# Inverse square roots by GpSimd's power operation in the projections and the first attention quarter, weight folds issued by item, first quarter reordered

## The edit

Every inverse square root of the first stage (`st_rstd`, `rope_rs`), of the first quarter's side work (`mini_rs`, `conv_rs`, `conv_r2`) and of attention blocks 0 to 2 (`att_rs`) moves from ScalarE to GpSimd, where `root` makes it of a multiply-add and a power of -0.5. The barrier is undone in part: SyncE and GpSimd no longer stand in it with their transfers, the wait for the shuffled rows moves to SyncE behind its first three loads, and GpSimd asks for the first two modulation weights before it. GpSimd's folds and loads get places in the table. The table is packed otherwise, the layer norm of a chunk goes tile by tile instead of all four tiles at once, and at the first item of a query block TensorE issues the side work or filler ahead of the value products, where it issued it behind.

```diff
...
@@ -90,49 +90,52 @@
     for i in range(4):
         put(3 + i, "S", 0, i)
         put(7 + i, "S", 1, i)
-        put(20 + i, "V", 0, i)
-        put(28 + i, "V", 1, i)
-    put(14, "Sx", 0)
-    put(16, "Sx", 1)
-    put(33, "norm")
-    put(38, "rs")
-    put(40, "mout")
-    put(50, "W")
-    put(51, "Wx")
-    for h, s in enumerate(range(27, 83, 7)):
-        put(s, "M", h)
-        put(s + 1, "Mx", h)
+        put(14 + i, "V", 0, i)
+        put(18 + i, "V", 1, i)
+    put(9, "Sx", 0)
+    put(12, "Sx", 1)
+    put(22, "norm")
+    put(26, "rs")
+    put(28, "mout")
+    put(34, "W")
+    put(35, "Wx")
+    for h in range(8):
+        put(25 + 6 * h, "M", h)
+        put(26 + 6 * h, "Mx", h)
     for c in range(5):
-        b = 36 + 40 * c if c < 4 else 196
+        b = 26 + 42 * c if c < 4 else 200
         if c < 4:
             for i in range(16):
                 put(b + 2 * i, "A", c, i // 4, i % 4, 4)
             for j in range(4):
                 put(b + 8 * j + 7, "Ax", c, j)
-            stats, rs, zn, th = b + 32, b + 35, b + 36, b + 38
-            zT, gap, r2, cT = b + 42, 5, b + 64, b + 70
+            stats, rs, zn, th, zT, gap, r2, cT = b + 32, b + 35, b + 36, b + 38, b + 45, 5, b + 68, b + 72
         else:
             for i in range(8):
                 put(b + 2 * i, "A", c, i // 2, i % 2, 2)
             for j in range(4):
                 put(b + 4 * j + 3, "Ax", c, j)
-            stats, rs, zn, th = b + 16, b + 19, b + 20, b + 27
-            zT, gap, r2, cT = b + 42, 4, b + 51, b + 54
+            stats, rs, zn, th, zT, gap, r2, cT = b + 16, b + 19, b + 20, b + 26, b + 34, 5, b + 45, b + 48
         put(stats, "st", c)
         put(rs, "crs", c)
-        put(zn, "zn", c)
         for t in range(conv_nt(c)):
-            put(th + t, "th", c, t)
-            put(th + t + 1, "z", c, t)
+            put(zn + 2 * t, "zn", c, t)
+            put(th + 2 * t, "th", c, t)
+            put(th + 2 * t + 2, "z", c, t)
             put(zT + gap * t, "zT", c, t)
             put(zT + gap * t + 1, "zTx", c, t)
-            put(zT + gap * t + 2, "pw", c, t)
-            put(zT + gap * t + 3, "hp", c, t)
-            step = 3 if c < 4 else 2
-            put(cT + step * t, "cT", c, t)
-            put(cT + step * t + 1, "cTx", c, t)
+            put(zT + gap * t + 3, "pw", c, t)
+            put(zT + gap * t + 4, "hp", c, t)
+            put(cT + 3 * t, "cT", c, t)
+            put(cT + 3 * t + 1, "cTx", c, t)
         put(r2, "r2", c)
         put(r2 + 1, "out", c)
+    for qb in range(3):
+        put(64 * qb + 67, "ars", qb)
+    for h in range(2, 8):
+        put(27 + 6 * (h - 2), "wl", h)
+    for i in range(30):
+        put(74 + 6 * i, "fold", i)
     return at
 
 
@@ -631,14 +634,9 @@
                 if q in OWNPOS:
                     e.wait_ge(S("pe_glu"), 2 * (GUNIT[(q, 3)] + 1))
 
-        def stage_end(e, me, k):
-            e.drain().then_inc(S("stage_" + me), 1)
-            for other in ENGS:
-                if other != me:
-                    e.wait_ge(S("stage_" + other), k)
-
-
-
+        def stage_wait(e, others):
+            for other in others:
+                e.wait_ge(S("stage_" + other), 1)
 
         def g_tiles(p):
             return 1 if p == HALO else 4
@@ -797,12 +795,17 @@
             for p in range(SPSH, NPOS):
                 for k in GS[p]:
                     shuffle(e, *k)
-            stage_end(e, "sp", 1)
+            stage_wait(e, ("pe", "dve", "act", "pool"))
 
             e.dma_start(out=ws, in_=ws_d).then_inc(S("ws_in"), 16)
+            e.dma_start(out=cbc, in_=cbc_d).then_inc(S("cbc_in"), 16)
             e.dma_start(out=gbc, in_=badag_d).then_inc(S("badag_in"), 16)
 
-            e.dma_start(out=cbc, in_=cbc_d).then_inc(S("cbc_in"), 16)
+            for b in range(2):
+                e.wait_ge(S(f"h_mv{b}"), HMV[NGP][b])
+            for v in G_SP:
+                e.wait_ge(S(f"h_sp{v}"), 256)
+            e.wait_ge(S("hx_mv"), 16 * 32)
             for i in range(30):
                 if i >= 2:
                     e.wait_ge(S("fold"), i - 1)
@@ -894,6 +897,48 @@
 
 
         def prog_pool(e):
+            own_n = [0]
+
+            def root(ap_in, ap_out, expo, scale):
+                e.tensor_scalar(out=ap_out, in0=ap_in, scalar1=scale, scalar2=EPS, op0=ALU.mult, op1=ALU.add).then_inc(S("pool_self"), 1)
+                own_n[0] += 1
+                e.wait_ge(S("pool_self"), own_n[0])
+                return e.tensor_tensor(out=ap_out, in0=ap_out, in1=expo, op=ALU.pow)
+
+            def half_power(n, k):
+                return vecs[:n, V_NH:V_NH + 1].broadcast_to([n, k])
+
+            def st_rstd(p):
+                n, k = g_rows(p), g_tiles(p)
+                e.wait_ge(S("st_mv"), p + 1)
+                root(mv[p % 2][:n, 0:k, 1], rstd[p % 2][:n, 0:k], half_power(n, k), 1.0).then_inc(S("st_rstd"), 1)
+
+            def rope_rs(r):
+                n = g_rows(RU[r][0])
+                e.wait_ge(S("rp_ms"), r + 1)
+                root(r_ms[r % 2][:n], r_ms[r % 2][:n], half_power(n, 8), 1.0 / 64.0).then_inc(S("rp_rstd"), 1)
+
+            def att_rs(qb):
+                e.wait_ge(S("at_ms"), qb + 1)
+                root(a_ms, a_ms, half_power(128, 8), 1.0 / 64.0).then_inc(S("at_rs"), 1)
+
+            def mini_rs():
+                e.wait_ge(S("mini_ms"), 1)
+                root(a_msx[0:8, 0:2], a_msx[0:8, 0:2], half_power(8, 2), 1.0 / 64.0).then_inc(S("mini_rs"), 1)
+
+            def conv_rs(c):
+                n, r0, nt = conv_rows(c), conv_qs(c)[0], conv_nt(c)
+                e.wait_ge(S("cv_mv"), c + 1)
+                if c >= 1:
+                    e.wait_ge(S("cv_b"), conv_base(c))
+                root(cmv[:n, r0:r0 + nt, 1], crs[:n, r0:r0 + nt], half_power(n, nt), 1.0).then_inc(S("cv_rs"), 1)
+
+            def conv_r2(c):
+                n, r0, nt = conv_rows(c), conv_qs(c)[0], conv_nt(c)
+                e.wait_ge(S("cv_ms"), conv_base(c) + nt)
+                rows = hms[:n, r0:r0 + nt, :].rearrange("p a b -> p (a b)")
+                root(rows, rows, half_power(n, 8 * nt), 1.0 / 64.0).then_inc(S("cv_r2"), 1)
+
             e.memset(Vx, 1.0).then_inc(S("vx_one"), 1)
             e.dma_start(out=ident, in_=ident_d).then_inc(S("id_in"), 16)
             for (i, part) in enumerate((0, 1)):
@@ -928,23 +973,23 @@
                     if h == 0:
                         tt.then_inc(S("rp_t2a"), 1)
                 tt.then_inc(S("rp_t2"), 1)
+                rope_rs(r)
                 e.wait_ge(S("rp_t2"), r + 1)
                 e.wait_ge(S("rp_t1"), r + 1)
                 e.tensor_tensor(out=r_t1[b][:n], in0=r_t1[b][:n], in1=r_t2[:n], op=ALU.add).then_inc(S("rp_add"), 1)
 
+            e.wait_ge(S("vecs_in"), 16)
+            st_rstd(0)
+            st_rstd(1)
             for p in range(NPOS):
+                if p + 2 < NPOS:
+                    st_rstd(p + 2)
                 for r in range(NRU):
                     if RPOS[r] == p:
                         rope_pool(r)
                 if 1 <= p <= SPSH:
                     for k in GS[p - 1]:
                         shuffle(e, *k)
-            for b in range(2):
-                e.wait_ge(S(f"h_mv{b}"), HMV[NGP][b])
-            for v in G_SP:
-                e.wait_ge(S(f"h_sp{v}"), 256)
-            e.wait_ge(S("hx_mv"), 16 * 32)
-            stage_end(e, "pool", 1)
 
 
             def cast_wup(i):
@@ -956,8 +1001,11 @@
                     e.wait_ge(S("pe_f"), USE[("md", h - 2)] + 1)
                 e.dma_start(out=wl[h % 2], in_=w_ada_d[MOD_LATE[h // 2]][:, :, (h % 2) * 512:(h % 2) * 512 + 512]).then_inc(S(f"wl_in{h % 2}"), 16)
 
+            e.wait_ge(S("xn_a"), NRM[NPOS - 1])
             load_wl(0)
             load_wl(1)
+            e.drain().then_inc(S("stage_pool"), 1)
+            stage_wait(e, ("pe", "dve", "act"))
             e.dma_start(out=pw2, in_=pw2_d).then_inc(S("pw2_in"), 16)
             fold = [0]
 
@@ -981,12 +1029,30 @@
                     e.tensor_tensor(out=stb[i % 2], in0=stg[i % 2], in1=gbc[:, 1, :], op=ALU.mult).then_inc(S("fold"), 1)
                 fold[0] += 1
 
-            for h in range(2, 8):
-                load_wl(h)
-            for i in range(30):
-                if i in (0, 6, 12, 18):
-                    cast_wup(i // 6)
-                fold_one()
+            folded, casts = [0], [0]
+
+            def folds(n):
+                for _ in range(n):
+                    if folded[0] in (0, 6, 12, 18) and casts[0] <= folded[0] // 6:
+                        cast_wup(folded[0] // 6)
+                        casts[0] += 1
+                    fold_one()
+                    folded[0] += 1
+
+            for s in range(256):
+                for (h,) in pieces("wl", s):
+                    load_wl(h)
+                for _ in pieces("rs", s):
+                    mini_rs()
+                for (c,) in pieces("crs", s):
+                    conv_rs(c)
+                for (c,) in pieces("r2", s):
```

(64 more changed lines are left out.)

## What the kernel has to compute

```python
u = adaln_modulate(x, shift1, scale1)                    # layer norm, then scale and shift from c
q, k, v, glu = split(u @ w_in)                           # 512, 128, 128, 1024 columns
q, k = rms_norm per head of 64, then axial rotary
attn = rms_norm(softmax(q k^T / 8) v)                    # 8 query heads, 2 kv heads, all 8192 keys
h = a * sigmoid(g); h = depthwise_conv(h, width 31)
h = silu(layer_norm(h)) @ w_conv_pw2; h = rms_norm per group of 64
x = layer_norm(ALPHA * x + gate1 * (concat([attn, h]) @ w_o))
u = adaln_modulate(x, shift2, scale2)
val, gt = split(depthwise_conv(u @ w_up, width 3))       # 2 x 2816 channels
x = layer_norm(ALPHA * x + gate2 * ((gelu(gt) * val) @ w_down))
```

## Baseline

| | before |
|---|---|
| time, median of 3 runs (lowest to highest) | 1994.08 us (1991.93 to 1999.51) |
| the profiled execution: time, span of its slowest core | 1993.3 us, 1991.6 us |
| spans of the 8 cores | 1962.8 to 1991.6 us |
| TensorE busy | 1642.3 us, 82% |
| ScalarE busy | 1453.4 us, 73% |
| VectorE busy | 1123.9 us, 56% |
| GpSimd busy | 383.7 us, 19% |

### Profiler output for the unedited kernel

One profiled execution on the slowest core, in us unless ns is written; L12 is line 12 of the kernel. 1 busy time (PEld: TensorE's weight loads), 2 busy tenths in 40 slices (PEclk: granted clock), 3 DMA queues, 4 the chain that ended last, 5 costly groups with the idle time before them and its releaser, 6 DMA issues.

```text
span 1991.6 us, 47350 instructions; the slowest of 8 cores (1962.8 to 1991.6 us)
## 1 busy us (share of the span) xinstructions
PE 1642.3 (82%) x16774; PEld 841.6 (42%) x16774; DVE 1123.9 (56%) x1974; ACT 1453.4 (73%) x1727; POOL 383.7 (19%) x328
## 2 busy tenths in 40 slices
PE   1575775888787778998999998988999898898797
PEld 1554553555444443543334433333433333343343
DVE  2577666245546634356674526666453766645784
ACT  1787776668877797778878876888887788884350
POOL 2255655102633401100000110000011000001141
PEclk9787887689888778789999998999999999999899
DMA  9934421199677421531123442222344212135761
GB/s 214 230 106 154 154 68 64 34 157 140 110 160 165 138 81 46 190 128 60 59 70 102 131 157 73 61 60 59 107 160 134 81 59 60 59 124 169 233 221 43
DMA packets 124821, 230.05 MB, mean 116 GB/s; under 512 B 18160, under 2 KB 64016, under 8 KB 123572
## 3 DMA queue, kind: packets, MB, share of 16 engines
q1 hardware_dynamic: 104292, 180.31, 29.0%
q0 software_dynamic: 20304, 46.71, 12.6%
HBM read 230.64 MB, written 34.09 MB: 133 GB/s over the span
## 4 chain that ended last, share of the span: by engine, by line
PE 58%; DVE 15%; ACT 8%; issue 7%; DMA 5%; POOL 3%; SPq 2%; DVEq 1%; POOLq 0%; ACTq 0%
PE ps L1187 14%; PE ps L1416 13%; PE ps L1174 13%; PE ps L1432 5%; ACT arena L2202 4%; DMA arena<-x_rot 3%; PE ps L1374 2%; PE ps L1448 2%; DMA arena<-w_ada_p 2%; PE ps L1233 1%; PE ps L1133 1%; DVE arena L1978 1%; ACT arena L2097 1%; DVE arena L1974 1%; POOL arena L754 1%
## 5 line engine op out<-in xcount | busy, mean ns | idle before, releaser
L2202 ACT ACTIVATE arena<-ps 128x1024 bf16<-128x1024 f32 x1024 | 1029.6, 1027 | 244.2 <-PE ps L1174 205.4
L1174 PE MATMUL ps<-arena 64*128 64x512 bf16 x2048 | 429.4, 414 | 66.2 <-ACT arena L2202 63.6
L1187 PE MATMUL ps<-arena 128*128 128x65 bf16 x8192 | 457.0, 201 | 25.5 <-DVE arena L1696 22.9
L1187 PEld LDWEIGHTS ps<-arena 128*128 128x128 bf16 x8192 | 328.1, 101 | 287.0 <-issue 286.7
L1416 PE MATMUL ps<-arena 128*128 128x512 bf16 x1408 | 376.8, 387 | 35.9 <-DVE arena L1980 19.2
L1174 PEld LDWEIGHTS ps<-arena 64*128 64x128 bf16 x2048 | 103.3, 94 | 390.8 <-issue 373.2
L997 POOL DMA_DIRECT2D x_s<-arena x17 | 9.8, 578 | 954.8 <-DVE arena L1906 954.8
L1416 PEld LDWEIGHTS ps<-arena 128*128 128x128 bf16 x1408 | 113.9, 99 | 123.7 <-issue 50.4
L1432 PE MATMUL ps<-arena 128*128 128x512 bf16 x528 | 148.4, 388 | 15.9 <-DVE arena L1882 9.8
L1978 DVE SCALAR_TENSOR_TENSOR arena<-ps,arena 128x511 f32<-128x511 f32 x176 | 131.7, 748 | 20.5 <-ACT arena L2336 5.2
L1980 DVE SCALAR_TENSOR_TENSOR arena<-ps,arena 128x510 f32<-128x510 f32 x176 | 131.7, 748 | 19.7 <-DVE arena L1978 1.8
(11 more groups left out here) (149 smaller groups left out, 1939.9 us busy)
## 6 DMA issues: line engine op xcount, KB each, us to landing
arena<-wup_s SPq DMA_DIRECT2D x220, 256.0 KB, 2.7
arena<-wdn_s SPq DMA_DIRECT2D x154, 256.0 KB, 3.5
arena<-x_rot SPq DMA_DIRECT2D x32, 1024.0 KB, 11.5
wup_s<-w_up_p POOLq DMA_DIRECT2D x4, 2816.0 KB, 29.4
arena<-w_dn_p SPq DMA_DIRECT2D x22, 512.0 KB, 4.3
arena<-w_ada_p POOLq DMA_DIRECT2D x8, 1024.0 KB, 11.2
arena<-x_rot SPq DMA_DIRECT2D x16, 512.0 KB
x_s<-arena POOLq DMA_DIRECT2D x16, 512.0 KB, 4.6
```

Source lines behind the costliest of these rows:

```text
L1174: mm = e.matmul(ps[:, 2 * (G % 2) + kv, :], lhsT=kT[hp, kt * 128:(kt + 1) * 128], rhs=qT[hp, qb, :], start=True, stop=True)
L1187: mm = e.matmul(ps[:, 4 + kv, j * 65:(j + 1) * 65], lhsT=P[G % NP][:, kv, j * 128:(j + 1) * 128], rhs=Vx[:, kt, kv, :], start=(kt == 0 and ...
L2202: e.activation(out=P[G % NP], in_=ps[:, 2 * (G % 2):2 * (G % 2) + 2, :], func=AF.Exp, scale=0.125).then_inc(S("exp_rdy"), 1)
```

## Measured

The kernel now needs 1.4% more time.

The changed kernel takes 2022.97 us (median of 4 runs) against 1995.8 us: a ratio of 1.0135, 95% interval 1.0095 to 1.0175, some 27 us slower: clear of the noise, though under 2%. The forecast was 42 us faster.

The account below looks back on a forecast made before the run. It took a four-engine chain to bound the projections, and TensorE and ScalarE alternating, held up by a side chain, the first quarter. Gains of 17, 16, 7 and 2 us sum to 42 of 1994: 1952 us, range 1922 to 1988.

Parts of the forecast that it names:

- What bounds the projections: Projections: no engine is full; the time is a chain through VectorE, ScalarE, TensorE and GpSimd, position after position.
- The roots' work on GpSimd: Projections: two small operations for each of some 45 roots, 0.5 to 1 us each, add 45 to 90 us to GpSimd.
- "it fits", net 2 us gained: Projections: GpSimd, busy 148 of 280 us, has room for the added root operations; net gain 2 us.
- The relief of ScalarE in the projections: Projections: ScalarE loses its roots, 7 table loads of 1.28 us on their line, and the loads that switch back.
- The strongest way to the other side: Layer norm's root waits on GpSimd, 60 us; other terms halve to 20, ScalarE relief brings 15: 2019 us; slower: chance 0.08.
- The conv module's layer norm tile by tile and the roots off ScalarE in the quarter, 16 us: First quarter: layer norm tile by tile, without ScalarE's two-step roots and table loads, gains 4 us for each of four chunks.
- The start of the quarter, 17 us: Barrier before first quarter: modulation weights asked for earlier, side work filling the gap, save 17 us of 8.4 plus 20.5 waits.
- Value products behind the filler at block starts, 7 us: First quarter, block starts: filler ahead of the value products covers 7 of the 22.9 us they wait for VectorE.

## Afterwards

### Why the prediction was wrong

The forecast was 1952 us, from 42 us of gains; the change made the kernel some 27 us slower. The main cause is the duration of GpSimd's power operation, 1.71 us for 8 elements of a partition and 5.55 us for 32. With nothing altered but every power replaced by a multiply (the output is then not the reference's), the mean span of the 8 cores goes from 2001.9 to 1954.1 us: 29.2 us ahead of attention (392.6 to 363.4) and 18.7 us in the first quarter (374.5 to 355.8), 48 us in all. Without that duration the change would be some 24 us faster than before (1978.1 us); with it it is some 24 us slower.

**What bounds the projections: right in form, not followed through.** The prediction called them a chain through four engines, position after position. They are a ring: GpSimd's rotation lets SyncE load the next tables and x, the load of 10.7 us lets VectorE take statistics, their root lets ScalarE normalise, and TensorE's projections of that come back to the rotation. One turn serves four positions: 74.2 us before, 84.6 us changed, and 73 to 74 us with a multiply for the power (core 1).

**The roots' work on GpSimd: right in the sum, not in its parts.** 45 to 90 us was estimated, at 0.5 to 1 us for each small operation; the trace has 82.4 us on core 1 (31 powers of 8 elements at 1.71 us, 14 of 4 elements at 1.02, and the multiply-adds at 0.20 to 0.41). The power of 8 elements was under-priced, the multiply-add over-priced, and that the sum fell inside was luck.

**The step that failed, in the projections: "it fits", net 2 us gained.** GpSimd's room was read as an average, 148 us of work and some 45 to 90 more in 280 us. That it stayed below full is true, it still idled 75 us for VectorE's statistics, and it did not help: at the places where the ring passes through GpSimd, a longer operation makes the turn longer although the engine idles elsewhere. Measured, the projections became 29.8 us longer (mean of 8 cores). With the power replaced by a multiply in the projections alone 28.0 of these were gone, with the same instructions in the same order: about half of the 55.5 us by which the powers became shorter. With all first-stage roots back on ScalarE 27.7 were gone. Why it is half, and not all or none, wasn't worked out.

**The relief of ScalarE in the projections: no net gain.** With GpSimd's roots as cheap as a multiply, ScalarE still free of its roots and of their table loads of 1.28 us, attention starts at 364.6 us against 362.8 before. "ScalarE: Activation LUTs" of the Trainium skill, in "What ACT_TABLE_LOAD costs", has a table load measured at about 1283 ns; the trace agrees, with 1283 ns for each of 17 loads in core 1's window 60 to 396 us before, and none in the changed kernel's. Two of them did stand in each turn of the ring; on the chain of the kernel before, core 1, window 140.5 to 214.6 us:

```profile
155.30 1.28 ACT L2078
...
190.23 1.28 ACT L2078
```

So there was something to take, some 2.6 us of a turn of 74.2. That it did not show may lie in the two operations of 0.2 to 0.4 us that each root still costs GpSimd; the two sides weren't measured apart.

**The strongest way to the other side: outcome right, mechanism half right.** The prediction's own worst case put the time at 2019 us, because the layer norm's root would wait on GpSimd behind rotations and shuffle issues, some 60 us in all. Those waits exist, 36.3 us of VectorE's time on core 1. But with the multiply 15.9 us of them stayed, and attention started only 1.8 us later than before the change: the place in the list is affordable while the operations are short. That 2019 lies near the measured time is in part luck. Taking either the layer norm's roots or the rotations' roots off GpSimd brought back 18.5 and 19.7 of the 29.8 us, both together 27.7.

**The conv module's layer norm tile by tile and the roots off ScalarE in the quarter, 16 us: a gain is there, but eaten.** The prediction gave GpSimd's roots in the quarter no price at all. The conv module's root on 128x32 takes 5.55 us, not the 0.5 to 1 us of a "small operation". Groups by shape of the changed kernel's quarter, core 1, window 395.9 to 772.4 us; L906 is the power:

```profile
L906 POOL TENSOR_TENSOR arena<-arena 128x32 f32<-128x32 f32 x4 | 22.2, 5555 | 0.6
L906 POOL TENSOR_TENSOR arena<-arena 128x8 f32<-128x8 f32 x3 | 6.0, 1991 | 0.4
L906 POOL TENSOR_TENSOR arena<-arena 128x4 f32<-128x4 f32 x4 | 4.1, 1024 | 0.6
```

Three of these four powers stand whole on the chain (window 375 to 800 us), and all powers together are 6.6% of the chain in the window of the groups, some 25 us:

```profile
532.99 5.46 POOL arena L906
...
597.47 5.67 POOL arena L906
...
718.69 5.68 POOL arena L906
```

What waits for it, window 395.9 to 772.4 us: VectorE (L1860) for GpSimd's root, and TensorE's conv transposes (L1333) for VectorE.

```profile
DVE arena L1860 <- POOL arena L906: 25.1, 5, 7.1
...
PE ps L1333 <- DVE arena L1860: 14.5, 5, 4.6
```

With every power a multiply these waits fall to 8.5 and 4.2 us (VectorE's wait for the root of an attention block grows from 1.6 to 8.1), and the quarter takes 355.8 us where it was 379.0 before the change and 374.5 with it. So the other parts of the change (the new table, the relief of ScalarE, tile by tile, the order at block starts, the altered barrier) are worth some 23 us in the quarter, of which the powers take back all but 4.5, and 4.5 us is less than the 8.6 us by which two kernels with the same instructions in the quarter differed. How the 23 us divide among those parts wasn't tried.

**The start of the quarter, 17 us: not seen.** The prediction took 17 us because the chain stood 20.5 us for modulation weights that GpSimd asked for only behind the barrier. With the change the two loads were asked for ahead of it, but GpSimd's drain was put behind them and stood for 25.1 us, in which the loads ran; only then could SyncE fetch the conv weights and VectorE build its matrices. The wait of 20.5 us for a load was turned into a wait of 25.1 us for a drain. With the drain ahead of the loads it left the chain, and the quarter was still 377.6 us against 374.0 (both with the first-stage roots on ScalarE): the shuffle issues on SyncE stood there in its place. The prediction read one wait of the boundary and took its length as its worth.

**Value products behind the filler at block starts, 7 us: not seen.** The prediction took 7 of the 22.9 us that TensorE's value products wait for VectorE. That idle time fell to 18.9 us, and all that follows the first quarter took 1234.8 us against 1236.3, less than the 4.9 us by which kernels with the same instructions there differ (1233.6 to 1238.5).

### What to carry to other kernels

Before moving an operation to an engine with spare time, ask whether that engine stands in a ring with the loads; if it does, price the move by the operation's length on the ring, not by the engine's busy share. Length times count is the upper bound; here about half of it was paid. An operation with a function inside (a power) is priced by its elements: measure one of each shape before a schedule is built on it. A wait on the chain is worth its length only when nothing else stands ready to take its place.

### What the runs showed of the hardware

GpSimd's power took 1.02 us on 128x4, 1.71 on 128x8 (1.99 in the quarter) and 5.55 on 128x32: from 4 to 8 elements 0.17 us each, from 8 to 32 elements 0.16 us each, so, as an estimate from these three, about 0.35 us and 0.16 us for every element of a partition. A multiply of the same tiles took 0.20, 0.28 and 0.37 us. The fold's multiply of 1024 elements took 2.39 us, 2.3 ns an element; the power takes some seventy times as long for one. "GPSIMD Engine Reference" of the Trainium skill, in "Elementwise — side-by-side cycle accounting", has an add of 2048 elements measured at 4497 ns, 2.2 ns an element, and the multiply here, at 2.3, is close to it.

A drain of GpSimd issued behind two of its own loads of 1 MB each stood 25.1 us on core 1's chain, and 20.5 to 24.9 us in four variants of the kernel; issued ahead of them it was off the chain's longest pieces. Whether it waits for the loads to land or for something else that the order changes, the runs do not tell.
